# Inner turns and down products of an expert moved into the next expert's step

## The diff under test

A step now does gate products, then the inner turns of the expert before, then up products, then the turns for the next pair, then the down products of the expert before. VectorE's copy of the turned values, ScalarE's copy and store of the result, and SyncE's load of the next down weights move with them. The passes of an expert with more than 64 rows stay at the head of its step. The loop over the experts is cut at another place, so that the first step has nothing to finish, and the last expert is finished behind the loop.

```diff
         def each_expert(eng, step):
-            def quad(q, last=False):
-                step(4 * q, 0, 2 * q, 0, nxt=(1, q, 2 * q + 1))
...
+            step(0, 0, 0, 0, nxt=(1, 0, 1), first=True)
+            with eng.Fori(0, E // 4 - 1) as q:
                 step(4 * q + 1, 1, 2 * q, 0, nxt=(1, q, 2 * q + 1))
...
+                step(4 * q + 4, 0, 2 * q + 2, 0, nxt=(1, q + 1, 2 * q + 3))
...
 # SyncE
-                def step(n, j, e, pair=None):
-                    sp.wait_ge(M["g0_mm"], done(l, n))
-                    part(e, j, 0)
-                    sp.wait_ge(M["gu_mm"], done(l, n))
-                    part(e, j, 1)
+                def step(n, j, e, e_down, pair=None):
+                    if e is not None:
+                        sp.wait_ge(M["g0_mm"], done(l, n))
+                        part(e, j, 0)
+                        sp.wait_ge(M["gu_mm"], done(l, n))
+                        part(e, j, 1)
                     if pair is not None:
                         rows_in(*pair)
-                    sp.wait_ge(M["down_mm"], done(l, n))
-                    part(e, j, 2)
+                    if e_down is not None:
+                        sp.wait_ge(M["down_mm"], done(l, n - 1))
+                        part(e_down, 1 - j, 2)
...
 # TensorE
+                def finish(n, j, p):
+                    landed(j, 2, p)
+                    pe.wait_ge(M["ht_ok"], done(l, n))
+                    pe.wait_ge(M["y_ok"], done(l, n - 2))
+                    carry(pe)
+                    down(hhT[:, j], j, M["down_mm"])
+
+                def inner_turns(n, j):
+                    pe.wait_ge(M["h_ok"], done(l, n))
+                    pe.wait_ge(M["ht_ok"], done(l, n - 2))
+                    carry(pe)
+                    h_turns(hh[:, j, :], j, M["ht_mm"])
...
                     gate_up(xt, j, 0, M["g0_mm"])
+                    if not first:
+                        inner_turns(n - 1, 1 - j)
                     landed(j, 1, p)
                     carry(pe)
                     gate_up(xt, j, 1, M["gu_mm"])
                     if nxt is not None:
                         pair_turns(j, *nxt)
-                    pe.wait_ge(M["h_ok"], done(l, n))
-                    pe.wait_ge(M["ht_ok"], done(l, n - 2))
-                    carry(pe)
-                    h_turns(hh[:, j, :], j, M["ht_mm"])
-                    landed(j, 2, p)
-                    pe.wait_ge(M["ht_ok"], done(l, n))
-                    pe.wait_ge(M["y_ok"], done(l, n - 2))
-                    carry(pe)
-                    down(hhT[:, j], j, M["down_mm"])
+                    if not first:
+                        finish(n - 1, 1 - j, p if j else p - 1)
...
                 each_expert(pe, step)
+                inner_turns(E - 1, 1)
+                finish(E - 1, 1, PAIRS - 1)
...
 # ScalarE: the copy and store of the result become finish(n - 1, ...) in the step of n
+                    act.wait_ge(M["silu_ok"], done(l, n - 1))
                     fn(st[0:1, 91:92], st[0:1, 90:91], ACT.Silu)
...
 # VectorE: the copy of the turned values becomes inner_turned(n - 1, ...) ahead of the product of n
+                    if not first:
+                        inner_turned(n - 1, 1 - j)
                     dve.wait_ge(M["silu_ok"], done(l, n))
...
```

More of the change, by code:

```diff
@@ L331, in each_expert @@
         def each_expert(eng, step):
-            def quad(q, last=False):
-                step(4 * q, 0, 2 * q, 0, nxt=(1, q, 2 * q + 1))
+            step(0, 0, 0, 0, nxt=(1, 0, 1), first=True)
+            with eng.Fori(0, E // 4 - 1) as q:
                 step(4 * q + 1, 1, 2 * q, 0, nxt=(1, q, 2 * q + 1))
[L336 to L341, removed]
+                step(4 * q + 2, 0, 2 * q + 1, 1, nxt=(0, q + 1, 2 * q + 2))
+                step(4 * q + 3, 1, 2 * q + 1, 1, nxt=(0, q + 1, 2 * q + 2))
+                step(4 * q + 4, 0, 2 * q + 2, 0, nxt=(1, q + 1, 2 * q + 3))
+            q = E // 4 - 1
+            step(4 * q + 1, 1, 2 * q, 0, nxt=(1, q, 2 * q + 1))
+            step(4 * q + 2, 0, 2 * q + 1, 1)
+            step(4 * q + 3, 1, 2 * q + 1, 1)
         def carry(eng):
@@ L444, in experts @@
                 rows_in(1, 1)
-                step(0, 0, 2 * EG, pair=(2, 0))
+                step(0, 0, 2 * EG, None, pair=(2, 0))
                 def quad(q, last=False):
[L448 to L451, removed]
+                    step(4 * q + 1, 1, 3 * EG + q, 2 * EG + q)
+                    step(4 * q + 2, 0, q + 1, 3 * EG + q, pair=(2 * q + 3, 1))
+                    step(4 * q + 3, 1, EG + q + 1, q + 1)
+                    step(4 * q + 4, 0, 2 * EG + q + 1, EG + q + 1, pair=None if last else (2 * q + 4, 0))
                 with sp.Fori(0, 6) as q:
@@ L455, in experts @@
                 quad(6, last=True)
-                step(E - 3, 1, E - 1)
+                step(E - 3, 1, E - 1, 3 * EG - 1)
+                step(E - 2, 0, None, E - 1)
             def slots_done(l, n):
@@ L947, in landed, with step @@
                     pe.wait_ge(slot_in[3 * j + k], p * 16 + (base_in[l][3 * j + k] + 16))
-                def step(n, j, p, lane, nxt=None):
+                def finish(n, j, p):
[9 more added lines that the diff above has]
+                    h_turns(hh[:, j, :], j, M["ht_mm"])
+                def step(n, j, p, lane, nxt=None, first=False):
                     def one_pass(c):
@@ L1372, in pair_turned, with finish, step @@
                     copy(flat(xT[:, lane, 0:4, :]), ps[:, 0, :]).then_inc(M["xa_ok"], 1)
-                def step(n, j, p, lane, nxt=None):
+                def finish(n, j, p):
+                    act.wait_ge(M["down_mm"], done(l, n))
+                    act.wait_ge(y_out[j], p * 32 + (32 * PAIRS * l + 32))
+                    carry(act)
+                    copy(yh[:, j, :], ps[:, 5 + j, :]).then_inc(M["y_ok"], 1)
+                    act.wait_ge(M["y_ok"], done(l, n))
+                    carry(act)
+                    store_rows(act, bass.ds(CAP * n, CAP), yh[:, j, :], y_out[j])
+                def step(n, j, p, lane, nxt=None, first=False):
                     def one_pass(c):
@@ L1835, in pair_turned, with inner_turned, step @@
                     v.tensor_copy(flat(xT[:, lane, 4:8, :]), ps[:, 1, :]).then_inc(M["xd_ok"], 1)
-                def step(n, j, p, lane, nxt=None):
+                def inner_turned(n, j):
+                    dve.wait_ge(M["ht_mm"], done(l, n))
+                    dve.wait_ge(M["down_mm"], done(l, n - 2))
+                    carry(dve)
+                    v.tensor_copy(flat(hhT[:, j]), ps[:, 4 + 3 * j, 0:256]).then_inc(M["ht_ok"], 1)
+                def step(n, j, p, lane, nxt=None, first=False):
                     def one_pass(c):
@@ L1856, in step @@
                         pair_turned(*nxt)
[L1857 to L1860, removed]
                 pair_turned(0, 0, 0)
                 each_expert(dve, step)
+                inner_turned(E - 1, 1)
             def combine(l, j):
```

## The program it belongs to

```python
def hier_moe(x, w_group, b_group, w_router, b_router, w_gate_up, w_down):
    ...
    top_v, top_i = lax.top_k(e_in_group, TOP_K_IN_GROUP)        # 2 of the 8 experts of one group
    ...
    def expert_block(a):
        xb, e = a
        gate, up = jnp.split(xb @ w_gate_up[e], 2, axis=-1)     # (1024, 2 x 512) for each expert
        return (jax.nn.silu(gate) * up) @ w_down[e]             # (512, 1024)
    ...
    y = jax.ops.segment_sum(yp[dest] * w_sorted[:, None].astype(x.dtype), tok_sorted, num_segments=n)
```

## Where the time went without the edit

| | before |
|---|---|
| time, median of 3 runs | 2130.27 us (2123.22 to 2137.07) |
| span of the profiled execution | 2128.1 us |
| TensorE busy | 1681.8 us (79%) |
| VectorE busy | 485.5 us (23%) |
| ScalarE busy | 337.1 us (16%) |
| HBM traffic over the span | 284 GB/s |
| chain that ended last | TensorE 59%, DMA 18%, VectorE 10%, issue 7% |

### One profiled run, no edit

One profiled execution on the slowest core, in us unless ns is written; L12 is line 12 of the kernel. 1 busy time (PEld: TensorE's weight loads), 2 busy tenths in 40 slices (PEclk: granted clock), 3 DMA queues, 4 the chain that ended last, 5 costly groups with the idle time before them and its releaser, 6 DMA issues.

```text
span 2128.1 us, 25379 instructions
## 1 busy us (share of the span) xinstructions
PE 1681.8 (79%) x8325; PEld 776.7 (36%) x8326; DVE 485.5 (23%) x1022; ACT 337.1 (16%) x665; POOL 120.6 (6%) x147
## 2 busy tenths in 40 slices
PE   5988778688966788888977569999758897877782
PEld 2433333345442443333332234444423333332331
DVE  1679344321140101000000142122401100000003
ACT  3022244222110011101110120001111011111011
POOL 0012000121110000000000100001110000000001
PEclk8999888798977999999999879999879999999997
DMA  9951596687027597999999940200478999999995
GB/s 353 416 182 71 181 335 237 210 267 287 1 113 310 218 407 298 420 420 423 421 423 422 363 160 0 79 0 2 198 285 344 365 416 420 424 423 421 423 421 197
DMA packets 144963, 604.27 MB, mean 284 GB/s; under 512 B 15951, under 2 KB 18288, under 8 KB 128361
## 3 DMA queue, kind: packets, MB, share of 16 engines
q1 hardware_dynamic: 113648, 522.55, 61.8%
q10 hardware_dynamic: 21025, 46.17, 5.7%
q0 software_dynamic: 10208, 34.48, 4.5%
HBM read 551.57 MB, written 52.01 MB: 284 GB/s over the span
## 4 chain that ended last, share of the span: by engine, by line
PE 59%; DMA 18%; DVE 10%; issue 7%; ACT 3%; SPq 1%; POOL 1%; ACTq 0%; DVEq 0%; POOLq 0%
PE ps L921 17%; PE ps L934 9%; PE ps L1046 8%; DMA ring<-in_w_down_dram 8%; DMA ring<-in_w_gate_up_dram 5%; PE ps L588 5%; PE ps L659 3%; PE ps L688 2%; PE ps L965 2%; DVE W L1537 1%; PE ps L977 1%; PE ps L783 1%; DMA ring<-in_w_ada_dram 1%; PE ps L533 1%; PE ps L509 1%
## 5 line engine op out<-in xcount | busy, mean ns | idle before, releaser
L921 PE MATMUL ps<-ring,W 128*64 128x512 f32 x2048 | 480.7, 618 | 70.8 <-issue 41.9
L921 PEld LDWEIGHTS ps<-ring,W 128*64 128x64 f32 x2048 | 178.6, 142 | 361.8 <-issue 360.1
L934 PE MATMUL ps<-ring,W 128*64 128x512 f32 x1024 | 237.2, 604 | 53.2 <-DVE W L1860 41.5
L1071 ACT ACTIVATE W<-ps 128x512 f32<-128x512 f32 (+3 forms) x244 | 138.1, 579 | 802.5 <-PE ps L934 339.6
L1854 DVE TENSOR_TENSOR W<-W,ps 128x256 f32<-128x256 f32 x64 | 27.0, 421 | 783.4 <-ACT W L1388 783.4
L1046 PE MATMUL ps<-hT,ring 128*128 128x512 f32 x384 | 168.0, 597 | 0.0
L934 PEld LDWEIGHTS ps<-ring,W 128*64 128x64 f32 x1024 | 81.9, 138 | 167.4 <-issue 167.4
L1046 PEld LDWEIGHTS ps<-hT,ring 128*128 128x128 f32 x384 | 72.8, 191 | 94.5 <-issue 94.5
L688 PE MATMUL ps<-ring,hT 128*128 128x512 f32 x192 | 88.7, 618 | 1.9 <-DVE W L1552 1.9
L1537 DVE SCALAR_TENSOR_TENSOR W<-W,prm 128x512 f32<-128x512 f32 x116 | 85.2, 802 | 0.0
L943 PE MATMUL ps<-C,W 128*128 128x128 f32 x256 | 46.6, 308 | 40.5 <-DMA W<-x_rows 40.5
(11 more groups left out here) (311 smaller groups left out, 1384.5 us busy)
## 6 DMA issues: line engine op xcount, KB each, us to landing
ring<-in_w_gate_up_dram SPq DMA_DIRECT2D x128, 2048.0 KB, 18.0
ring<-in_w_down_dram SPq DMA_DIRECT2D x64, 2048.0 KB, 18.8
ring<-in_w_ada_dram SPq DMA_DIRECT2D x24, 2048.0 KB, 9.1
x_rows<-X ACTq DMA_DIRECT2D x1, 18944.0 KB, 70.9
ring<-in_cache_k_dram SPq DMA_DIRECT2D x64, 256.0 KB, 3.2
W<-x_rows SPq DMA_DIRECT2D x32, 512.0 KB, 17.1
x_rows<-W ACTq DMA_DIRECT2D x128, 128.0 KB, 6.9
ring<-in_cache_v_dram POOLq DMA_DIRECT2D x48, 256.0 KB, 5.3
```

What stands on the lines that cost most here:

```text
L921: x = mm(ps[CAP * z:CAP * z + CAP, 2 + j, :], xt[:, k, :], at[:, :, 256 * z:256 * z + 256], start=(k == 0), stop=(k == KD - 1))
L934: x = mm(ps[CAP * z:CAP * z + CAP, 5 + j, :], ht[:, k % 2, CAP * (k // 2):CAP * (k // 2) + CAP], ring[:, 3 * j + 2, at:at + 512], start=(k ...
L1071: return fn(out, src, ACT.Copy, **k)
```

## Timing with the edit

The kernel now needs 4.8% more time.

| | before | after |
|---|---|---|
| median | 2131.39 us (2123.22 to 2137.07, 4 runs) | 2234.82 us (2226.89 to 2245.51, 4 runs) |
| span of the profiled execution | 2128.1 us | 2243.6 us |
| HBM traffic over the span | 284 GB/s | 269 GB/s |
| mean granted TensorE clock | 0.914 | 0.877 |

The kernel became slower: the ratio after to before is 1.0483 (95% interval 1.0445 to 1.0522), 103 us.

What follows compares the result with a forecast made beforehand. The prediction took the stream of weights, not TensorE, to bound the experts' stage. 7 x 8 = 56 us of idle DMA, less 5 us gain, less a few us already dry, gave +45 us: 2175 us, range 2145 to 2200 us.

Steps and rivals of the forecast that it cites:

- Main cause: Experts' stage, experts with over 64 rows: passes wait for the down load issued last, DMA then idles; 7 x 8 = 56 us.
- The stream of weights is the bound, and TensorE's saved idle time is worth little: Experts' stage: DMA always busy at 421 GB/s; nearly all of TensorE's removed idling, 35.8 and 41.5 us, is off the path.
- The length of the wait: Before a pass's down products: TensorE waits some 12 us for the down load, which lands 18.8 us after its issue.
- seven experts of nine: Nine experts have passes; the first of each layer has its weights loaded ahead, so seven lose 8 us each, 56 us.
- 8 us for each: Idle DMA per expert with passes: down products 1.93 us, first gate products about 4, new load's start about 2.
- The experts with several passes: Where the queue was already dry before, as ahead of the load at 819.54, a few us come off the loss.
- The gain: First steps of a layer: less TensorE idling before the inner turns and the down products saves 5 us.

## Review

### Why the prediction found the mechanism and missed the size

The prediction was 2175 us (2145 to 2200); the kernel took 2234.82 us. Slower was right, and the cause is the one that it named. The size was not: the sum gave +45 us, and the measured loss is 103 us.

**Main cause, as forecast.** An expert with more than 64 rows does its further passes at the head of its step. With the change, the load of its down weights is issued only when the step before ends, behind all other loads in flight, and the pass's down products wait for it: 151.1 us in nine waits, against 5.6 us in two before. When it lands the queue is empty (a dry stretch), and no load follows until the pass and the first gate products are done. Idle DMA in these stretches rose from 44.4 to 155.4 us, 111 of the 115.5 us between the profiled spans. With the passes reading the down slot of the expert before, which was loaded earlier, and nothing else altered, the kernel took 2114.67 us; with only the late wait added to the kernel before it took 2248.99 us, against 2129.78 us without it.

**The stream of weights is the bound, and TensorE's saved idle time is worth little: right.** Without further passes the two orders took 2049.33 and 2053.74 us, with overlapping intervals, though the changed order had taken 64.5 us of TensorE's waits for VectorE away.

**The length of the wait: 12 us forecast, 17 measured (151.1 / 9).** It was worked out from the median landing time of 18.8 us. In one of the nine, followed through the timeline, the load was issued at 890.04 us and landed 26 us later; at the 407 GB/s of that wait this is an estimated five loads of 2 MB. This error cost nothing by itself, since the DMA engines work through the wait (share 0.94 to 0.99 from 900 to 915 us); it is the time after it that is lost. The Trainium skill's page "DMA: Bandwidth & Descriptors", section "Queues, rings and completion order", says that each DMA engine consumes the descriptors of a ring in order. The trace fits this: once that load had landed, the DMA share was 0.00 from 916 to 922 us, so nothing issued ahead of it was left.

**Step that failed, first part: seven experts of nine.** The prediction counted nine experts with passes, rightly, and set two aside because the first of each layer has its weights loaded ahead. But the first expert with passes is the fourth in one layer and the third in the other, where all weights come through the ring. All nine waited. These two had been partly dry before, and added 10.1 and 7.2 us.

**Second part: 8 us for each, whatever the number of passes.** For the five experts with a single pass that had no dry stretch before, the idle DMA was 10.5 to 12.1 us, 56.5 us in all. The sum of 8 us was the pass's down products (1.93 us), the first gate products (about 4 us) and the start of a load (about 2 us). In the one followed through the timeline the last two held: the gate products took 3.65 us, and from the end of the traffic to the end of the wait and from the issue to the next traffic some 2 us went by. What was missing is 1.57 us of loop behind the pass, left out of the sum, and the clock. TensorE had idled through the wait, and its granted clock had fallen to 0.50 (1.2 of 2.4 GHz), so the pass's down products took 3.64 us and not 1.93, behind each of the nine waits. The Trainium skill's "TensorE: Matmul & The Clock Gate", section "Part 1: The HAM clock gate", describes the low clock as the state that activity releases; the trace agrees, with a clock of 0.50 in the idle wait and through the pass's down products, and 1.00 from 921 us on, behind them.

**Third part: the experts with several passes.** Two have three passes and one has two. The prediction took something off for them, since their queue had been dry before too. It should have added: before, the first pass ran while loads were still in flight; with the change even the first one ends with an empty queue, and the others follow in it. Two of these experts went from 11.7 to 32.2 us and from 5.6 to 22.3 us of idle DMA, 37 us together; the third is among the two above. The three parts make up the 111 us: 17 for the two experts left out, 57 where five times 8 had been put, and 37 where two times 8, less a few, had been put.

**The gain: 5 us forecast, 15.1 us measured** (2129.78 to 2114.67 us with the wait taken away, passes and all). The dry stretches that remain there are 35.3 us against 44.4 before, so 9 us of it is seen, at experts with passes. Without passes the changed order was 4.4 us ahead, near the forecast but within the spread of the runs. Whether that is the rest was not shown.

### What to carry to other kernels

When a stage is bound by a stream of loads through a ring of slots, look for the consumer that needs the load issued last: whoever waits for it lets the queue run empty, and what follows until the next slot comes free is lost, even if TensorE is busy in it. Moving a product later also moves the refill of its slot; check every reader of that slot, the rare path at the head of the next step too, not only the product that was moved. Price such a gap from the end of the traffic to its return, once for each place, with everything that stands ahead of the next issue (several passes, loops), and with the products at the clock that TensorE has after the wait.

### What the runs showed of the hardware

With the same products, a wait alone slowed what came after it. The down products of a pass, 32 matmuls, took 1.93 us at a granted clock of 1.00 in the kernel before. Behind a wait of 19 us, in which the granted clock had fallen to 0.50 and TensorE was idle, they took 3.64 us, still at 0.50. And the stream came back at once: in the dry stretch that ended with the load issued at 925.59 us, the DMA share from 926 to 927 us was 0.99 already.
